# One decoder layer: the end of the mixing stage re-ordered, three closing embedding tiles kept on chip, the gate weights loaded later

**Profiler page.** One profiled execution on the slowest core, in us unless ns is written; L12 is line 12 of the kernel. 1 busy time (PEld: TensorE's weight loads), 2 busy tenths in 40 slices (PEclk: granted clock), 3 DMA queues, 4 the chain that ended last, 5 costly groups with the idle time before them and its releaser, 6 DMA issues. The chain is left out here.

```text
span 1346.8 us, 23342 instructions
## 1 busy us (share of the span) xinstructions
PE 1232.1 (91%) x8637; PEld 925.8 (69%) x8637; DVE 768.8 (57%) x1383; ACT 581.0 (43%) x1033; POOL 200.7 (15%) x270
## 2 busy tenths in 40 slices
PE   6999999996898999999999956799999999887996
PEld 4659999994565776776767634577677677645885
DVE  2333555318755747747558218677777777733663
ACT  2322222212333434444343212677777777743332
POOL 0000000000110211211211000323323233110000
PEclk9999999995898999999899878899999999998998
DMA  6311336304520330320320119589999999954641
GB/s 205 110 38 50 94 93 156 111 6 123 191 70 1 98 97 1 97 82 16 97 63 19 47 36 354 193 318 367 362 362 375 384 361 358 395 199 158 201 146 48
DMA packets 92603, 218.33 MB, mean 162 GB/s; under 512 B 14955, under 2 KB 58555, under 8 KB 79486
## 3 DMA queue, kind: packets, MB, share of 16 engines
q1 hardware_dynamic: 74558, 173.78, 36.7%
q10 hardware_dynamic: 8496, 27.02, 5.4%
q0 software_dynamic: 9504, 16.93, 3.4%
HBM read 184.42 MB, written 46.76 MB: 172 GB/s over the span
## 5 line engine op out<-in xcount | busy, mean ns | idle before, releaser
L1714 DVE SCALAR_TENSOR_TENSOR expert_parts<-expert_weights,lasting,expert_parts 128x512 fp32r<-128x512 f32 x264 | 182.1, 748 | 29.0 <-ACT expert_parts L1706 9.2
L644 PE MATMUL psum<-split_parts 128*128 128x344 f32 x1224 | 194.2, 321 | 0.0
L644 PEld LDWEIGHTS psum<-split_parts 128*128 128x128 f32 x1224 | 193.9, 188 | 0.1
L1658 PE MATMUL psum<-expert_parts,row_parts 128*128 128x512 f32 x792 | 190.5, 396 | 0.0
L1706 ACT ACTIVATE expert_parts<-expert_weights,lasting 128x512 fp32r<-128x512 f32 x264 | 175.6, 715 | 11.4 <-PE psum L1658 8.0
L1658 PEld LDWEIGHTS psum<-expert_parts,row_parts 128*128 128x128 f32 x792 | 147.5, 190 | 30.2
L1676 PE MATMUL psum<-expert_weights,experts 128*128 128x512 f32 x264 | 120.2, 598 | 5.6 <-issue 4.6
L1387 PE MATMUL psum<-decode_and_mix 128*128 128x512 f32 x256 | 123.0, 626 | 0.7 <-ACT decode_and_mix L1270 0.7
L1413 PEld LDWEIGHTS psum<-decode_and_mix 64*64 64x64 f32 x2560 | 84.8, 134 | 42.8 <-issue 42.7
L1413 PE MATMUL psum<-decode_and_mix 64*64 64x64 f32 x2560 | 95.9, 221 | 15.4 <-DVE decode_and_mix L1149 6.7
L1010 POOL TENSOR_TENSOR decode_and_mix<-decode_and_mix,lasting 128x8 f32<-128x8 f32 (+2 forms) x33 | 44.0, 1342 | 318.4 <-DVE decode_and_mix L1106 236.3
(11 more groups left out here) (388 smaller groups left out, 1784.1 us busy)
## 6 DMA issues: line engine op xcount, KB each, us to landing
expert_weights<-in_w_gate SPq DMA_DIRECT2D x33, 1024.0 KB, 9.9
expert_weights<-in_w_up SPq DMA_DIRECT2D x33, 1024.0 KB, 17.7
expert_weights<-in_w_down SPq DMA_DIRECT2D x33, 1024.0 KB, 12.7
project<-in_w_in SPq DMA_DIRECT2D x18, 512.0 KB, 5.0
expert_weights<-ye_d SPq DMA_DIRECT2D x16, 512.0 KB, 7.6
conv_out_d<-project ACTq DMA_DIRECT2D x12, 512.0 KB, 3.1
decode_and_mix<-conv_out_d SPq DMA_DIRECT2D x8, 768.0 KB, 7.5
until_mixed<-in_x_prompt SPq DMA_DIRECT2D x8, 512.0 KB, 4.7
```

The costliest lines, as they stand in the source:

```text
L644: mm = nc.tensor.matmul(thirds(u)[:, b], w[:, u, k, :], x[:, k, b * TB:(b + 1) * TB], start=(i == 0 and k == 0), stop=(i == 2 and k == KD ...
L1658: mm = nc.tensor.matmul(bank(2 + s.v), x[s.v][:, k, :], w[:, k], start=(k == 0 and i == 0), stop=(k == KD - 1 and i == 2))
L1714: mm = nc.vector.scalar_tensor_tensor(wguL[:, k].rearrange("p (i n) -> p i n", i=2), wgu[s.u][:, :, k], g_ffn[:, k:k + 1], wguH[:, k].bitc ...
```

**Old kernel.**

| | before |
|---|---|
| time, median of 3 | 1350.77 us (1345.75 to 1351.46) |
| profiled execution | 1348.64 us |
| its span | 1346.8 us |
| TensorE busy (matmul) | 1232.1 us, 91% |
| VectorE busy | 768.8 us, 57% |
| ScalarE busy | 581.0 us, 43% |
| mean granted TensorE clock | 0.954 |
| highest rate of the DMA engines in a fortieth of the span | 395 GB/s |

**Computes.**

```
def layer(h, p, kv_cache, conv_prev, S0, lw, rel_bias):
    ...
    h = h + jnp.concatenate([o_att, o_dn], axis=-1) @ w_out
    h = h + hier_moe(rmsnorm(h, norm_ffn), w_rg, w_re, w_gate, w_up, w_down)
    h = h + (p.astype(h.dtype) @ w_pp) * jax.nn.sigmoid(rmsnorm(h, norm_ple) @ w_pg)
    return h, k_new, v_new, conv_new, S_new
```

**Change tried.** Mixing: the rows are transposed before they are scaled, and the scale is put on the logits instead; the scaled rows are stored later in each tile. In the last tile's ending, the state's increments come behind the projection, and VectorE adds them to the state behind the residual. Start of the experts: six embedding tiles are made there in place of five; the second block's rows are transposed inside the first block's up product, between its sixth and seventh of eight slices. Closing: the order of tiles is 6, 7, 8, 0 to 5; the three tiles made behind the experts stay on chip, so nothing of them is stored or read back. The 4 MB of gate weights, which were loaded ahead of the last three down weights, are loaded behind them, as two transfers of 2 MB; ScalarE's first four splits of gate weights keep their place in its program, ahead of the last block's SiLU. The second tile's transposition moves into the first gate product. The core of the diff (`EB` is the number of early embedding tiles):

```diff
 v.wait_ge(S("h_out"), 16 * t)
+v.wait_ge(S("xs2"), t)
 V.tensor_tensor(hh_[0:R], xres[0:R], flat(2, 2)[0:R], ALU.add).then_inc(S("h"), 1)
...
 v.wait_ge(S("lg_ps"), t + 1)
-V.tensor_copy(dst, bank(5)[0:R, 0:NG + NE]).then_inc(S("lg"), 1)
+v.wait_ge(S("r_x"), t + 1)
+V.tensor_scalar(dst, bank(5)[0:R, 0:NG + NE], rsx[0:R], None, ALU.mult).then_inc(S("lg"), 1)
...
 outputs(NT - 1)
-state(NT - 1)
 gated(NT - 1)
...
 residual(NT, P)
+state(NT - 1)
 mean_rows(NT, P)
...
 act.wait_ge(S("h"), t + 1)
-act.wait_ge(S("xT2_ps"), t)
 act.wait_ge(S("xs_out"), 16 * t)
...
     A.activation(pT[g], flat(6 * g, 2).rearrange("p (a q) -> p a q", q=P), ACT.Copy).then_inc(S(f"pT{g}"), 1)
-    if g == 0:
-        store_rows(t, R, rows)
 turned_rows(t, R)
...
 A.activation(mix[:, 0:4, :], bank(4).rearrange("p (f q) -> p f q", q=P), ACT.Copy).then_inc(S("mixA"), 1)
+store_rows(t, R, rows)
...
 norm_rows(NT, P, slice(SEQ - P, SEQ))
+turned_rows(NT, P)
 store_rows(NT, P, slice(SEQ - P, SEQ))
-turned_rows(NT, P)
 act.wait_ge(S("h_out"), 16 * (NT + 1))
...
 def turn_rows(t, R):
-    pe.wait_ge(S("xs2"), t + 1)
     for k in range(KD):
-        mm = T.transpose(flat(2, 2)[:, k * P:k * P + R], xs2[0:R].rearrange("p (c k) -> p k c", k=KD)[:, k, :], ident[0:R, 0:R])
+        mm = T.transpose(flat(2, 2)[:, k * P:k * P + R], hh_[0:R].rearrange("p (c k) -> p k c", k=KD)[:, k, :], ident[0:R, 0:R])
     mm.then_inc(S("xT2_ps"), 1)
...
 project(P, mix, 0, 4)
-increments(NT - 1)
 turn_out(NT - 1)
...
 project(P, mix, 4, 8).then_inc(S("proj_ps"), 1)
+increments(NT - 1)
 pe.wait_ge(S("h"), NT + 1)
...
 wpg, gfB = late.take(KD, D), late.take(D)
-EB = 5
+EB, KEPT = 6, 5
 late.at = 0
 wpp, pin = late.take(KE, D), late.take(EB, PLE)
-pTs, ppo = [late.take(KE, P) for _ in range(2)], [late.take(D) for _ in range(EB)]
+pTs, ppo = [late.take(KE, P) for _ in range(2)], [late.take(D) for _ in range(KEPT)]
 until_routed = ExitStack()
...
-def up_block(pe, s):
+def up_block(pe, s, following=None):
     pe.wait_ge(S("xL" + s.h), s.m + 1)
...
     for k in range(KD):
+        if following and k == 6:
+            turn_block(pe, following)
         for i, (x, w) in enumerate(((xgH, wguH), (xgL, wguH), (xgH, wguL))):
...
-                sp.wait_ge(S("pp_out"), 16 * EB)
-                sp.dma_start(wpg, I["w_ple_gate"][0].rearrange("(p k) n -> p k n", k=KD)).then_inc(S("wpg"), 16)
                 next_down(sp, slot(NE // U, -2), NE - 2)
...
                 sp.dma_start(pin2[0:DEC, NT - EB], I["p_sample"][0, :, 0, :]).then_inc(S("p_late"), 16)
+                sp.wait_ge(S("pp_first"), 16)
+                sp.wait_ge(S("pp_out"), 16 * (EB - 1))
                 sp.dma_start(gfB, I["norm_final"].partition_broadcast(P)).then_inc(S("gf"), 16)
...
                 next_down(sp, slot(NE // U, 0), more)
+                for k in range(0, KD, 4):
+                    sp.dma_start(wpg[:, k:k + 4], w_gate[:, k:k + 4]).then_inc(S("wpg"), 16)
                 sp.wait_ge(S("xgT_ps3"), NE // U)
-                sp.dma_start(hf[0], h_d[tokens(0), :]).then_inc(S("hf0"), 16)
-                sp.dma_start(hf[1], h_d[tokens(1), :]).then_inc(S("hf1"), 16)
+                def load_rows(t):
+                    R, rows = closing(t)
+                    sp.dma_start(hf[t % 4][0:R], h_d[rows, :]).then_inc(S(f"hf{t % 4}"), 16)
+
+                load_rows(0)
+                load_rows(1)
                 sp.wait_ge(S("down3"), NE // U)
-                for t in (2, 3):
-                    sp.dma_start(hf[t], h_d[tokens(t), :]).then_inc(S(f"hf{t}"), 16)
+                load_rows(2)
+                load_rows(3)
...
 def load_embedding(t):
-    R, rows = (P, tokens(t)) if t < NT else (DEC, tokens(t))
-    if t >= 3:
-        sp.wait_ge(S("pg"), t - 2)
+    R, rows = closing(t)
+    sp.wait_ge(S("pg"), t - 2)
     sp.dma_start(pp[t % 3][0:R], pp_d[rows, :]).then_inc(S(f"pp{t % 3}"), 16)
...
 load_outputs(1)
-sp.wait_ge(S("pp_kept"), NTT)
-for t in range(3):
-    load_embedding(t)
-sp.wait_ge(S("pp_late"), 16 * (NTT - EB))
 for t in range(2, NTT):
-    R, rows = (P, tokens(t)) if t < NT else (DEC, tokens(t))
     if t >= 4:
         sp.wait_ge(S("h3"), t - 3)
-        sp.dma_start(hf[t % 4][0:R], h_d[rows, :]).then_inc(S(f"hf{t % 4}"), 16)
+        load_rows(t)
     load_outputs(t)
-    if t >= 3:
+    if t >= NTT - EB:
         load_embedding(t)
...
     turn_hidden(pe, slot(n, u - 1))
-if not last:
+if seen >= 1 and not last:
     turn_block(pe, slot(n, u + 1))
-up_block(pe, slot(n, u))
+up_block(pe, slot(n, u), following=slot(n, u + 1) if seen == 0 else None)
 if seen >= 1:
...
 for m in range(2):
+    if t == 0 and m == 1:
+        turn(1)
     mine = slice(m * 512, (m + 1) * 512)
...
 turn(0)
-turn(1)
 for t in range(NTT):
...
     hidden_out(v, slot(n, u - 1))
-if not last:
+if seen == 0:
+    low_weights(v, slot(n, u + 1), (0, 1))
+    low_rows(v, slot(n, u + 1))
+    low_weights(v, slot(n, u + 1), (2,))
+elif not last:
     low_rows(v, slot(n, u + 1))
...
 v.wait_ge(S("sgf"), t + 1)
-v.wait_ge(S(f"pp{t % 3}"), 16 * (t // 3) + 16)
+if t < NTT - EB:
+    v.wait_ge(S("pp_kept"), EB + t + 1)
+else:
+    v.wait_ge(S(f"pp{t % 3}"), 16 * (t // 3))
 V.tensor_tensor(sgf[t % 2], sgf[t % 2], pp[t % 3], ALU.mult).then_inc(S("pg"), 1)
...
-v.wait_ge(S("wpg"), 16)
+v.wait_ge(S("wpg"), 32)
 for k in range(6):
...
 weights_low(6)
+weights_low(7)
+low(0)
 sum_in(1)
-low(0)
-weights_low(7)
 mean_in(0)
...
     act.wait_ge(S("pp_ps"), t + 1)
-    out = ppo[t] if t < EB else ppo2
-    if t > EB:
-        act.wait_ge(S("pp_late"), 16 * (t - EB))
+    out = ppo[t % KEPT] if t < EB else pp[t - EB]
+    if t == KEPT:
+        act.wait_ge(S("pp_first"), 16)
     nc.scalar.activation(out[0:R], flat(4 + 2 * (t % 2), 2)[0:R], ACT.Copy).then_inc(S("pp_kept"), 1)
-    act.wait_ge(S("pp_kept"), t + 1)
-    act.dma_start(pp_d[t * P:t * P + R, :], out[0:R]).then_inc(S("pp_out" if t < EB else "pp_late"), 16)
+    if t < EB:
+        act.wait_ge(S("pp_kept"), t + 1)
+        act.dma_start(pp_d[t * P:t * P + R, :], out[0:R]).then_inc(S("pp_out" if t else "pp_first"), 16)
...
     keep_embedding(t, P)
-    if t >= 1:
+    if 1 <= t <= 4:
         high_weights(act, slot(0, 0), (t - 1,))
...
 def gate_weights(k):
-    act.wait_ge(S("wpg"), 16)
+    act.wait_ge(S("wpg"), 32)
     act.wait_ge(S("wL"), 4 * NE)
...
 def body(n, u, seen, last=False):
-    if not last:
+    if seen == 0:
+        high_weights(act, slot(n, u + 1), (0, 1))
+        high_rows(act, slot(n, u + 1))
+        high_weights(act, slot(n, u + 1), (2,))
+    elif not last:
         high_rows(act, slot(n, u + 1))
```

More of the change, by code:

```diff
@@ L1593, in program @@
         xg += [mem.take(D) for _ in range(U - 1)]
-        sg = [mem.take(DE) for _ in range(2)]
-        hm = [mem.take(DE) for _ in range(2)]
+        halves = mem.take(2 * 2 * DE)
+        sg = [halves[:, i * DE:(i + 1) * DE] for i in range(2)]
+        hm = [halves[:, (2 + i) * DE:(3 + i) * DE] for i in range(2)]
         hT = [mem.take(KE, P) for _ in range(2)]
@@ L1782, in program @@
         pTs2 = [inputs_end.take(KE, P) for _ in range(2)]
-        ppo2 = xg[1]
         hf = [xg[3], xg[2]] + [wd[1][:, k] for k in range(2)]
@@ L1786, in program @@
         y0, y1 = first[0:2], first[2:4]
-        pp = [wpp2[:, 0], wpp2[:, 1], pin2.rearrange("p t n -> p (t n)")]
+        pp = [xg[0], xg[1], halves]
         sgf, of = [wd[0][:, k] for k in range(2)], ye
@@ L1792, in tokens, with closing @@
             return slice(t * P, t * P + P) if t < NT else slice(SEQ, TOK)
+        def closing(t):
+            tile = (EB + t) % NTT
+            return (P if tile < NT else DEC), tokens(tile)
         def turned(t):
@@ L1802, in _ @@
             def _(sp):
+                w_gate = I["w_ple_gate"][0].rearrange("(p k) n -> p k n", k=KD)
                 sp.dma_start(rc, I["cst"][:, C_END:]).then_inc(S("rc"), 16)
@@ L2349, in close @@
                 def close(t):
-                    R = P if t < NT else DEC
+                    R, rows = closing(t)
                     act.wait_ge(S("h3"), t + 1)
@@ L2355, in close @@
                     act.wait_ge(S("of"), t + 1)
-                    act.dma_start(O["y_prompt"][0, tokens(t), :] if t < NT else O["y_sample"][:, 0, :], of[t % 2][0:R]).then_inc(S(f"out{t % 2}"), 16)
+                    act.dma_start(O["y_prompt"][0, rows, :] if R == P else O["y_sample"][:, 0, :], of[t % 2][0:R]).then_inc(S(f"out{t % 2}"), 16)
                 keep_turned(EB, P)
```

**After the run.** Change in run time: -1.0%.

The whole change took 1336.08 us in the median of 19 executions, beside 1349.62 us of the kernel before: a ratio of 0.990, with a 95% interval of 0.9875 to 0.9925, so 13.5 us less. The profiled execution took 1327.49 us with a span of 1325.7 us; it is one of the short ones (all but one disturbed execution lie between 1327.15 and 1343.95 us). The following table says where it went. It cuts each trace at five marks: the last tile's first product of sums (a), VectorE's first instruction of the expert stage (b), the third block's up product (c), the last SiLU (d), the first gate product (e) and the last tile's sigmoid (f). All figures are differences of start times in the timelines, in us.

The account below looks back on a forecast made before the run. The prediction saw TensorE waiting in a serial chain at the mixing's end and between the last experts and the closing. About 10.5 us there, 1 us in the loop and about 6 us at the closing, together about 17: 1334 us, range 1325 to 1343.

Parts of the forecast that it names:

- The output gate would no longer wait for the increments: Mixing's end: gate ready while the projection's first half still runs, so transpositions start some 5.5 us earlier.
- Without the gap the 16 products: Mixing's end, projection's second half: 16 products of 9.31 us, partly at half clock, should need about 7 us.
- Transposing unscaled rows: Mixing's end: takes the square, the power and the 1.15 us scaling off the way to the logits, about 3 us.
- One microsecond in the loop: Loop of the mixing: 1 us gained in all.
- A draw at the start of the experts: Start of the experts: the early transposition gains what the sixth embedding tile costs.
- The last block would end 6 us later: End of the experts: 4.56 us down-weight wait goes, but late gate weights and ScalarE's splits end the block some 6 us later.
- The landing of the gate weights: End of the experts: issued near 1178.5 us behind the last down weights, 5 MB at 395 GB/s land near 1194 us.
- The first gate product would still start 6 us earlier: Closing: store waits of 9.03 us and two shorter go; first gate product starts about 6 us before 1228.12 us.

**Why the prediction was right.**

The main cause of the measured 13.5 us is the re-ordered ending of the mixing stage: from the last tile's first product to the next stage it fell from 94.71 to 84.10 us, by 10.6 us, and the kernel with this part alone took 1341.32 us beside 1350.67 us, while all the rest of the change alone took 1347.85 us, which can't be told from before. In four traces with this ending the stretch took 82.6 to 84.1 us, in two with the old one 94.7 and 96.8 us. The forecast of 1334 us, 1325 to 1343 us, holds the measured 1336.08 us. Its terms, one by one:

- The output gate would no longer wait for the increments (the products that update the state of the delta rule), 5.5 us: right. The transpositions of the gated output began 5.6 us behind the end of the projection's first half before and at its end with the change, 5.7 us earlier. With the increments re-ordered alone, the products' clock included, the stretch fell by 8.2 us.
- Without the gap the 16 products of the projection's second half would need 7 us in place of 9.31: right, 7.13 us, at a granted clock of 1.00 in place of 0.76.
- Transposing unscaled rows would take 3 us off: right. TensorE's start on them came 3.3 us earlier relative to the products ahead of it, and with this part alone the stretch fell by 3.7 us. The barrier gave half a microsecond back: VectorE waited 2.47 in place of 1.96 us for the stage's end. The store of the scaled rows is now issued 3.3 us after the transposition begins, where it went out ahead of it before. In the five traces with unscaled rows the next stage began 4.77 to 4.86 us after that issue, while VectorE waited anything from 1.96 to 3.52 us for it; in the four with a wait above the 1.96 us of before, the store and not VectorE seems to bound the stage's end.
- One microsecond in the loop: not there. A pass at the full clock takes 51.43 us with the change and 51.45 without.
- A draw at the start of the experts: wrong by 2.2 us. The early transposition and the sixth embedding tile did cancel up to the first up product (48.07 us after the stage's start in place of 48.59), but the first block then took 13.63 us to the second's up product in place of 11.12: the up product with the transposition inside it takes 1.6 us longer, and the SiLU's table load, behind ScalarE's work for the second block, comes 0.9 us later. This cost of the early transposition was put at nothing.
- The last block would end 6 us later, with the wait of 4.56 us for the down weights gone: under-sized. The wait went, but counted from the third block the last SiLU came 8.1 us later (320.60 us in place of 312.47) and the last down product ended 8.6 us later (329.4 us in place of 320.8). Not reckoned was TensorE's clock behind the wait: the engine stood for 12.1 us, and its last eight products took 6.62 us at a mean granted clock of 0.55 in place of 3.67 us at 1.00, 2.95 us more. Without that the forecast of 6 us would have been close. The Trainium skill's page "TensorE: Matmul & The Clock Gate" (Part 1, "What's actually happening") says that the throttled state is the default and activity releases it; the trace agrees, with the engine idle ahead of the slow products. The landing of the gate weights, forecast 15.5 us after their issue, took 15.9 us. But its working does not give that: 5 MB at 395 GB/s are about 13 us. The DMA engines did move 390 GB/s in that time, 6.2 MB in all, so more than the 5 MB reckoned was on its way; that the landing agreed is in part luck.
- The first gate product would still start 6 us earlier: it was 4.2 us (350.24 to 346.07 us from the third block), the re-ordered closing gave 12.3 us from the last SiLU on, of which the 8.1 us of the last block went off again. The waits for stores, 9.03 us and two shorter ones in the chain of before, are gone from the chain; how much of the 12.3 us is due to the three tiles kept on chip, to the tile made earlier and to the order of tiles no run tells apart.

The first three terms were measured as 5.7, 2.2 and 3.3 us; with 0.5 us of the transpositions of the gated output themselves and 0.2 us behind the transposed rows, less 1.3 us by which the projection's first half ended later in this trace (66.5 us after the last tile's first product in place of 65.1 us), they make the 10.6 us. Whole times show the ending as one: with the re-ordered increments alone the kernel took 1349.65 us, with the unscaled rows alone 1350.9 us, beside 1350.28 us, neither clear of the spread, so the two halves rest on the stretches.

So the sum was 17 us where the stretches give 12.8 us and the medians 13.5: 1 us of loop and 2.2 us at the experts' start are missing, and about 2 us at the last block. All three misses go the same way, and the range was wide enough for them. The direction of each large term held.

Loading the gate weights behind the last down weights, taken alone, is the part that lost, as the stretches show. With the two transfers put back ahead of the last three down weights and the rest of the change kept, the stretch from the third block to the last SiLU was 309.39 us, 11.2 us less. The kernel took 1328.5 us (four executions, with an interval that overlaps that of the whole change, so the whole times leave it open). There the down products waited 2.88 us again. The Trainium skill's page "DMA: Bandwidth & Descriptors" (section "Queues, rings and completion order") says that each DMA engine consumes a ring's descriptors in order; the traces agree as far as they go: the down products waited 2.88 us with 4 MB issued ahead of their weights, and not at all with the 4 MB behind. The place of ScalarE's splits was not the whole of it: with all eight splits behind the last block's copy, the last SiLU came early, but TensorE waited 11.46 us for ScalarE at the embedding tiles, and the kernel took 1336.3 us.

**What to carry to other kernels.**

Where an engine runs its program in order, a load that is moved later is charged at the first instruction on that engine that needs it, and everything behind it in its program waits too: look at what stands behind that wait before the load is moved. At the end of a loop, work that nothing more depends on (a last state update) belongs behind the chain that the next stage waits for, and a scale of rows can be put on a small result in place of the large operand. When single parts are worth less than the spread between executions, compare stretches between marks in the traces as well as whole times.

**What was not expected of the hardware.**

The spread between executions goes with TensorE's granted clock. The seven executions of the whole change up to 1331.9 us had a mean granted clock of 0.958 to 0.962, the eight from 1339.2 us on 0.952 to 0.957. The loop of the mixing shows it best: passes with the same work took 51.46 us at a granted clock of 1.00, 52.57 us at 0.97 and 61.24 us at 0.89. In the kernel before, two passes of 56.91 and 54.58 us lost 8.6 us against the 51.45 us of the others, which accounts for most of the 8.4 us by which the two profiled spans differ ahead of the changed ending (the whole change's trace lost 1.4 us in one pass of 52.86 us). In the pass of 56.91 us TensorE also stood for 2.02 us with no releaser that the profile shows. The views of that pass and the next (stretch, length, busy time of TensorE, its weight loads, VectorE, ScalarE and GpSimd, then the granted clock, DMA share and GB/s), and the line of the stand in the timeline:

```profile
394.53:451.44 56.91, 52.56 (x609) 38.17 (x607) 33.81 (x82) 21.68 (x53) 9.16 (x7) 0.94 0.19 59
451.44:502.89 51.45, 49.15 (x608) 35.82 (x606) 33.70 (x82) 21.68 (x53) 9.15 (x7) 1.00 0.21 64
```

```profile
421.05 0.35 PE L1413 MATMUL psum<-decode_and_mix 64*64 64x64 f32 x5 [2.02 <-issue]
```

The stand goes with a long pass. In six of the eight traces TensorE stood for 1.4 to 2.0 us in this pass, and it took 55.3 to 61.2 us; in the other two, the whole change and the one with its splits moved, no such stand is seen, and it took 52.9 and 51.7 us. So part of what the profiled execution of the whole change gained ahead of the changed ending is that this stand was missing from it. What causes the stand, and what lets the clock fall in one execution's pass and not in another's, stays open; passes without a stand lost time too (54.58 us in the kernel before).
